# Applying the norm gain of the FFN input after the transposition, as one value per partition

**Profiler page.** The page is one execution under the profiler, slowest core; times in us unless marked ns, Lnnn a source line. Parts: engine busy times, 40 slices in busy tenths (PEclk is TensorE's granted clock), DMA queues, the critical chain, the costliest instruction groups (busy, mean ns, idle before and its releaser), DMA issues.

```text
span 369.6 us, 5307 instructions; the slowest of 8 cores (366.2 to 369.6 us)
## 1 busy us (share of the span) xinstructions
PE 353.5 (96%) x1918; PEld 298.6 (81%) x1918; DVE 294.5 (80%) x362; ACT 250.9 (68%) x365; POOL 51.5 (14%) x57
## 2 busy tenths in 40 slices
PE   8899999999999899999989999988899999999993
PEld 8799998888889789887778886766778888888872
DVE  2754836657768688877989999999999889999993
ACT  2556835545638798876786985854697777777761
POOL 1746800000322310000000051000210000000001
PEclk9999999999999999998999999999999999999998
DMA  5999934623344997857679999999999999999701
GB/s 132 340 298 328 315 125 140 184 78 86 113 172 85 268 336 231 276 171 227 233 220 246 327 313 336 343 317 346 319 321 343 326 320 336 336 327 313 295 1 57
DMA packets 26537, 91.29 MB, mean 247 GB/s; under 512 B 3656, under 2 KB 3912, under 8 KB 26504
## 3 DMA queue, kind: packets, MB, share of 16 engines
q1 hardware_dynamic: 25216, 87.26, 73.9%
q10 hardware_dynamic: 1296, 3.71, 3.6%
HBM read 88.07 MB, written 0.52 MB: 240 GB/s over the span
## 4 chain that ended last, share of the span: by engine, by line
PE 66%; DVE 18%; issue 5%; ACT 4%; DMA 4%; POOL 1%; SPq 0%; DVEq 0%; POOLq 0%; ACTq 0%
DVE w_lo L1068 11%; PE acc L1535 8%; PE acc L1541 8%; PE acc L1538 7%; PE acc L406 5%; PE acc L407 5%; PE acc L408 5%; PE wide L1518 3%; PE wide L1517 3%; PE wide L1523 3%; PE turn_ps L1648 2%; DMA x_in<-in_x_blocks 2%; ACT w_hi L845 2%; DMA raw<-in_weights 2%; PE acc L1598 2%
## 5 line engine op out<-in xcount | busy, mean ns | idle before, releaser
L1068 DVE TENSOR_TENSOR w_lo<-raw,w_hi 128x1024 fp32r<-128x1024 f32 x56 | 68.7, 1245 | 11.4 <-ACT w_hi L845 10.8
L1068 DVE TENSOR_TENSOR w_lo<-raw_keys,w_hi 128x1024 fp32r<-128x1024 f32 x50 | 61.3, 1250 | 4.0 <-ACT w_hi L845 3.2
L845 ACT ACTIVATE w_hi<-raw 128x1024 fp32r<-128x1024 f32 x56 | 57.6, 1055 | 1.7 <-PE pv_ps L1603 0.9
L845 ACT ACTIVATE w_hi<-raw_keys 128x1024 fp32r<-128x1024 f32 x50 | 51.2, 1053 | 1.0 <-PE acc L1541 1.0
L1068 DVE TENSOR_TENSOR w_lo<-raw_heads,w_hi 128x1024 fp32r<-128x1024 f32 x24 | 28.2, 1219 | 1.3 <-ACT w_hi L845 1.1
L1535 PE MATMUL acc<-w_hi,hT_hi 128*128 128x512 f32 x88 | 28.6, 406 | 0.0
L1541 PE MATMUL acc<-w_lo,hT_hi 128*128 128x512 f32 x88 | 27.6, 394 | 0.0
L1538 PE MATMUL acc<-w_hi,hT_lo 128*128 128x512 f32 x84 | 26.4, 396 | 0.0
L406 PE MATMUL acc<-xg,w_hi 128*128 128x512 f32 x64 | 25.4, 397 | 0.0
L407 PE MATMUL acc<-xg,w_hi 128*128 128x512 f32 x64 | 25.1, 393 | 0.0
L408 PE MATMUL acc<-xg,w_lo 128*128 128x512 f32 x64 | 25.1, 392 | 0.0
(11 more groups left out here) (261 smaller groups left out, 873.3 us busy)
## 6 DMA issues: line engine op xcount, KB each, us to landing
raw<-in_weights SPq DMA_DIRECT2D x56, 512.0 KB, 8.7
raw_keys<-in_weights SPq DMA_DIRECT2D x50, 512.0 KB, 17.3
raw_heads<-in_weights SPq DMA_DIRECT2D x24, 512.0 KB, 18.0
raw_tail<-in_weights SPq DMA_DIRECT2D x10, 512.0 KB, 17.8
raw<-in_x_rows SPq DMA_DIRECT2D x8, 512.0 KB, 13.1
x_in<-in_x_blocks SPq DMA_DIRECT2D x5, 512.0 KB, 13.2
x_in<-in_x_blocks SPq DMA_DIRECT2D x6, 256.0 KB, 9.5
gates<-in_b_branch ACTq DMA_DIRECT2D x3, 512.0 KB, 7.9
```

The lines of the kernel that those rows point to most:

```text
L845: act.activation(out, in_, ACT.Copy).then_inc(signal, 1)
L1068: dve.tensor_tensor(out, whole, f32(high), ALU.subtract).then_inc(signal, 1)
```

**Starting point.**

| what | value |
|---|---|
| median of 3 runs | 371.04 us (371.03 to 372.02) |
| the profiled execution | 371.67 us, span of its slowest core 369.6 us |
| busy share PE / DVE / ACT / POOL | 96% / 80% / 68% / 14% |
| busy in 215 to 260 us | PE 42.24, DVE 44.34, ACT 29.29, POOL 6.58 us; DMA share 1.00, 331 GB/s |
| busy in 275 to 360 us | PE 84.81, DVE 78.08, ACT 65.26 us; DMA share 0.87, 291 GB/s |
| GpSimd `x·g_ffn` (L1420), `g_mix·g_ffn` (L1422) | start 216.79 and 220.18 us, 3.31 and 3.28 us |
| load of `g_ffn_pre`, broadcast | 512 KB, issued at 191.2 us |
| ScalarE Identity with scale on 128x128 from PSUM (L847) | 0.371 us |
| VectorE waits in 190 to 262 us | 0.5 us, once, for ScalarE's `w_hi` |

**Task.**

```python
def rmsnorm(x, g):
    r = lax.rsqrt(jnp.mean(x * x, axis=-1, keepdims=True) + EPS)
    return (x * r) * g
...
x = x + rmsnorm(merged @ w_out, g_mix_post)
h = rmsnorm(x, g_ffn_pre)
a, c = jnp.split(h @ w_ffn_in, 2, axis=-1)
x = x + rmsnorm((jax.nn.silu(a) * c) @ w_ffn_out, g_ffn_post)
```

**Change tried.**

`g_ffn_pre` is loaded as 8 rows of 128 values, turned by one TensorE transposition into a tile `g_ffn` of 128x8 (one value per partition and block of columns), and applied when the turned rows are read from PSUM: four ScalarE activations with a scale and four VectorE operations for each half, each of 128 columns, where one of 512 columns stood on either engine. Both GpSimd products and the broadcast load go. `m·g_mix` now serves the turn and the residual, so the two `post_scaled` passes of VectorE go too. The last broadcast gain is loaded one step earlier.

```diff
@@ -69,7 +69,7 @@
 FOX_ORDER = (1, 0, 3, 2, 5, 4, 7, 6)
 UNITS = [("fox", h) for h in FOX_ORDER] + [("swa", kv) for kv in range(2)] + [("mem", 0)]
 BRANCHES = ("fox", "swa", "mem")
-GAINS = ("g_mix_post", "g_ffn_pre", "g_ffn_post")
+GAINS = ("g_mix_post", "g_ffn_post")
 
 SMALL = dict(ident=(0, 128), rope=(128, 384), sel=(384, 392), g_pre=(392, 400), g_mem=(400, 408))
...
@@ -370,7 +370,7 @@
                 softmax()
             if (u, n) == (10, 1):
                 self.add("out_split", 0)
-            if u == 9 and n >= 1:
+            if u == 9 and n in (1, 2):
                 self.add("load_gain", n - 1)
 
     def outputs(self, u):
...
@@ -478,7 +479,8 @@
     mem_rows = k_raw[:, 1, 0:N_MEM]
 
     queries.close()
-    gains = sb("gains", [P, 3, D])
+    gains = sb("gains", [P, len(GAINS), D])
+    g_ffn_rows = sb("g_ffn_rows", [P, HALF])[0:KD, 0:P]
     x_own = sb("x_own", [P, D])
     raw_tail = sb("raw_tail", [P, len(TAIL_FROM), PIECE])
...
@@ -992,6 +993,14 @@
                                                   turned_queries(n)[HD * odd:HD * (odd + 1), :, :], ACT.Copy)
                     last.then_inc(turn_hi, 1)
                     continue
+                if name.startswith("x1_"):
+                    act.wait_ge(g_ffn_ready, 1)
+                    for i in range(4):
+                        k = 4 * int(name[-1]) + i
+                        last = act.activation(hT_hi[:, k, :], turn_ps[:, n % 2, P * i:P * (i + 1)], ACT.Identity,
+                                              scale=g_ffn[:, k:k + 1])
+                    last.then_inc(turn_hi, 1)
+                    continue
                 target = turn_target(name)[0]
                 if name[0] == "p" and int(name[1:].split("_")[0]) >= 1:
                     act.wait_ge(pv_done, int(name[1:].split("_")[0]))
...
@@ -1007,6 +1016,8 @@
                     act.wait_ge(km_lo_done, 2)
                     act.wait_ge(turned, made("mq"))
                     act.dma_start(x_own[:], d["x_rows"][0]).then_inc(x_own_loaded, 16)
+                if n == 0:
+                    act.dma_start(g_ffn_rows, d["g_ffn_pre"].rearrange("a (k p) -> (a k) p", p=P)).then_inc(g_ffn_loaded, 16)
                 act.dma_start(gains[:, n, :], d[GAINS[n]][0:1, :].to_broadcast([P, D])).then_inc(gains_loaded, 16)
             elif kind == "mem":
                 t, = a
...
@@ -1042,6 +1053,8 @@
             elif kind == "residual":
 
                 act.activation(silu[:, 0, 0:1], minus_half[:], ACT.Silu)
+                act.wait_ge(g_ffn_turned, 1)
+                copy(g_ffn[:], pv_ps[:, 0:KD], g_ffn_ready)
             elif kind == "x1_square":
                 for h in range(2):
                     cut = slice(HALF * h, HALF * (h + 1))
...
@@ -1070,11 +1083,6 @@
         def scaled_low(out, whole, factor, high, signal):
             dve.scalar_tensor_tensor(out=out, in0=whole, scalar=factor, in1=f32(high),
                                      op0=ALU.mult, op1=ALU.subtract).then_inc(signal, 1)
-
-        def post_scaled(h, g):
-
-            cut = slice(HALF * h, HALF * (h + 1))
-            dve.tensor_tensor(x1[:, cut], bank(g), gains[:, 0, cut], ALU.mult).then_inc(acc_freed[g % ACC], 1)
 
         dve.memset(ones, 1.0).then_inc(ready, 1)
...
@@ -1246,6 +1254,15 @@
                                                  f32(fq_hi[own, odd::2, :]), ALU.subtract)
                     last.then_inc(turn_lo, 1)
                     continue
+                if name.startswith("x1_"):
+                    dve.wait_ge(g_ffn_ready, 1)
+                    for i in range(4):
+                        k = 4 * int(name[-1]) + i
+                        last = dve.scalar_tensor_tensor(out=hT_lo[:, k, :], in0=turn_ps[:, n % 2, P * i:P * (i + 1)],
+                                                        scalar=g_ffn[:, k:k + 1], in1=f32(hT_hi[:, k, :]),
+                                                        op0=ALU.mult, op1=ALU.subtract)
+                    last.then_inc(turn_lo, 1)
+                    continue
                 high, out = turn_target(name)
                 low(out, turn_result(n, name), high, turn_lo)
             elif kind == "fox_read":
...
@@ -1298,24 +1315,18 @@
 
                 h, g, w = a
                 dve.wait_ge(m_squared, h + 1)
-                dve.wait_ge(gains_merged, 1)
+                dve.wait_ge(gains_loaded, 16 * len(GAINS))
                 cut = slice(HALF * h, HALF * (h + 1))
-                dve.tensor_tensor(m_scaled[:, cut], bank(g), gains[:, 1, cut], ALU.mult).then_inc(m_scaled_done, 1)
-                if h == 0:
-                    post_scaled(h, g)
+                dve.tensor_tensor(m_scaled[:, cut], bank(g), gains[:, 0, cut], ALU.mult).then_inc(acc_freed[g % ACC], 1)
             elif kind == "residual":
-                ga, gb = a
                 dve.wait_ge(m_rooted, 1)
                 dve.tensor_scalar(root_diag, ident, stat[:, 4:5], None, ALU.mult).then_inc(rooted_diag, 1)
-                post_scaled(1, gb)
-                dve.wait_ge(*freed(ga))
                 dve.wait_ge(x_own_loaded, 16)
             elif kind == "x1":
                 h, = a
                 cut = slice(HALF * h, HALF * (h + 1))
-                if h == 1:
-                    dve.wait_ge(*freed(plan.residual[1]))
-                dve.scalar_tensor_tensor(out=x1[:, cut], in0=x1[:, cut], scalar=stat[:, 4:5], in1=x_own[:, cut],
+                dve.wait_ge(*freed(plan.residual[h]))
+                dve.scalar_tensor_tensor(out=x1[:, cut], in0=m_scaled[:, cut], scalar=stat[:, 4:5], in1=x_own[:, cut],
                                          op0=ALU.mult, op1=ALU.add).then_inc(x1_done, 1)
             elif kind == "hidden":
                 j, g, w = a
...
@@ -1329,7 +1340,7 @@
                 h, = a
                 cut = slice(HALF * h, HALF * (h + 1))
                 dve.wait_ge(y_squared, h + 1)
-                dve.tensor_tensor(part[:, cut], wide[:, h, :], gains[:, 2, cut], ALU.mult).then_inc(y_scaled, 1)
+                dve.tensor_tensor(part[:, cut], wide[:, h, :], gains[:, 1, cut], ALU.mult).then_inc(y_scaled, 1)
             elif kind == "finish":
                 dve.wait_ge(y_rooted, 1)
                 dve.wait_ge(y_scaled, 2)
...
@@ -1412,14 +1423,6 @@
                 t, = a
                 pool.wait_ge(mem_squared, t + 1)
                 root(mem_ssq[:, t:t + 1], mem_msq[:, t:t + 1], mem_rstd[:, t:t + 1], mem_meaned, t + 1, mem_rooted)
-            elif kind == "attention_read":
-
-                pool.wait_ge(out_lo_done, 2)
-                pool.wait_ge(x_own_loaded, 16)
-                pool.wait_ge(gains_loaded, 48)
-                pool.tensor_tensor(x_scaled_own, x_own[:], gains[:, 1, :], ALU.mult).then_inc(x_scaled_ahead, 1)
-                pool.wait_ge(x_scaled_ahead, 1)
-                pool.tensor_tensor(gains[:, 1, :], gains[:, 0, :], gains[:, 1, :], ALU.mult).then_inc(gains_merged, 1)
             elif kind == "residual":
                 root_of_halves(0, m_squared, m_meaned, m_rooted)
             elif kind == "x1_square":
...
@@ -1568,10 +1571,14 @@
                 h, = a
                 n = plan.turn_of[f"x1_{h}"]
                 pe.wait_ge(turn_lo, n - 1)
-                pe.wait_ge(x_scaled_ahead, 1)
+                pe.wait_ge(x_own_loaded, 16)
+                if h == 0:
+                    pe.wait_ge(g_ffn_loaded, 16)
+                    pe.wait_ge(pv_kept, len(UNITS))
+                    pe.transpose(pv_ps[:, 0:KD], g_ffn_rows, ident[0:KD, 0:KD]).then_inc(g_ffn_turned, 1)
                 for i in range(4):
                     at = P * (4 * h + i)
-                    pe.matmul(turn_ps[:, n % 2, P * i:P * (i + 1)], x_scaled_own[:, at:at + P], ident,
+                    pe.matmul(turn_ps[:, n % 2, P * i:P * (i + 1)], x_own[:, at:at + P], ident,
                               start=(i == 0), stop=False, skip_group_check=True)
             elif kind == "v":
                 i, pieces = a
...
@@ -1639,7 +1646,7 @@
                     pe.wait_ge(gate_dve, 3)
                 pe.wait_ge(*turn_needs(name))
                 if name.startswith("x1_"):
-                    pe.wait_ge(m_scaled_done, int(name[-1]) + 1)
+                    pe.wait_ge(*freed(plan.residual[int(name[-1])]))
                 for i, source in enumerate(turn_source(name)):
                     out = turn_ps[:, n % 2, P * i:P * (i + 1)]
                     if name.startswith("x1_"):
```

More of the change, by code:

```diff
@@ L457, in build_program @@
     minus_half = sb("minus_half", [P, 1])
+    g_ffn = sb("g_ffn", [P, KD])
     ssq, msq, rstd = (sb(n, [P, NB]) for n in ("ssq", "msq", "rstd"))
@@ L535, in build_program @@
     o = sb("o", [P, 2, HALF], F32, "right", late)
-    x_scaled_own = o[:].rearrange("p a n -> p (a n)")
     o_low = sb("o_low", [P, HALF], F32, "right", late)
@@ L597, in build_program @@
     x1_done, x1_squared, x1_meaned, x1_rooted = (sem(n) for n in ("x1_done", "x1_squared", "x1_meaned", "x1_rooted"))
```

(4 more changed lines are left out.)

**Outcome.** Run time stayed within half a per cent, down by 0.4%.

| | before | after |
|---|---|---|
| median of 22 runs each, taken together | 371.36 us | 370.21 us |
| ratio, 95% interval | | 0.996 (0.9947 to 0.9974) |
| span of the slowest core, profiled execution | 369.6 us | 368.4 us |
| mean span of the 8 cores | 367.9 us | 366.6 us |

The change makes the kernel 0.4% faster, about 1.5 us by the ratio (1.0 to 2.0); 2.3 us were forecast. The ratio compares only executions in which no group of cores ran at a lowered clock, while the medians take in all of them.

What follows compares the result with a forecast made beforehand. VectorE was taken to set the pace between 190 and 262 us, with TensorE waiting for its low weight halves. 371.0 less 2.7 plus 0.4 gave 368.7 us, between 367.3 and 370.6.

Steps and rivals of the forecast that it cites:

- a gain of 2.7 us: Around the two dropped GpSimd products: 3.8 us of VectorE time given back, of which 2.7 us was taken as gained.
- a loss of 0.4: Residual stage and third FFN piece together: 0.5 us saved at the diagonal, 0.6 and 0.3 us lost.
- VectorE sets the pace there, and each microsecond given back to it up to what TensorE waits is gained: Between 190 and 262 us: VectorE gets back 3.8 us; TensorE can take over its waits, 1.7 or about 3 us.
- The DMA engines are full, and part of the lead must come from one load less: DMA at 331 GB/s: one 0.5 MB broadcast less brings landings forward about 1.6 us; the rest comes from their lead.
- VectorE scales the diagonal 0.5 us sooner: Residual stage: factor ready at 265.37, diagonal scaled at 265.98; with two passes less it comes at once, 0.5 us saved.
- Four short copies cost 0.6 us ahead of the first FFN matmul: One 0.60 us copy becomes four of 128 columns at 0.37 each, overlapped about 1.2 us; 0.6 us lost.
- The low halves may delay the third FFN piece by 0.3 us: VectorE's low halves grow some 0.5 us each and may delay the split the third FFN piece needs by 0.3 us.
- The way to the other side: the weights land no earlier, and the short passes add over a microsecond: VectorE's lead ends in DMA waits; short copies and passes add over 1 us in the residual: 372.3 us; slower, chance 0.06.

**Why the prediction was right in its direction and too large in its size.**

The forecast was 368.7 us, 2.3 us less than before. Measured was a ratio of 0.996 (0.9947 to 0.9974), about 1.5 us less.

The main cause of the outcome: two GpSimd products of 128x1024, which had run against VectorE's weight splits (its subtractions of 128x1024 that give `w_lo`), are gone. That saves 3.2 us: from VectorE's last pass ahead of the first product to GpSimd's first operation of the first root it took 46.23 us before and 43.03 us after, on the mean of the 8 cores. With the two products alone put back into the changed kernel, the same stretch took 46.22 us and the kernel ran at 1.0063 of the time before. The change then loses 1.9 us of this in the stage behind: up to the diagonal it saves 0.59 us, up to the first FFN matmul it loses 0.55, and up to the turn of the first hidden block 1.96. The forecast was a gain of 2.7 us and a loss of 0.4. The gain was taken 0.5 us too low and the loss 1.5 us too low; the two misses partly cancel, and so far the nearness of the total is luck.

- *VectorE sets the pace there, and each microsecond given back to it up to what TensorE waits is gained.* The mechanism is right: on the slowest core VectorE was busy for 45.84 of the 46.50 us of that stretch before and for 42.18 of 43.03 us after. The limit was too low. On four cores, where the first product ran between two splits, VectorE got back 3.8 us (a pair of splits from 4.55 to 2.35 us, a single one from 2.77 to 1.21) and on the other four 3.2; the path got 3.5 and 2.9. The forecast took 2.7, since TensorE's waits came to 1.7 us, or about 3 by the late starts of its matmuls, and since it took DMA for a second limit. The Trainium skill ("SBUF — State Buffer", "SBUF: two separate sides") says that a VectorE operation with two SBUF inputs and a GpSimd operation that reads SBUF exclude each other on a shared port pair. By that rule, the traces agree: the splits have both inputs in SBUF, and a stretched one ends 1.07 or 1.08 us after GpSimd's product, which is nearly its whole own length (two in a row take 2.35 us), so it ran behind the product and not beside it. The pass `gates<-acc`, with an input from PSUM, keeps its 0.74 us beside the product.
- *The DMA engines are full, and part of the lead must come from one load less.* Wrong as a limit. With 448 KB of the load put back alone, the stretch took 42.91 us, no more than the 43.03 without it. At a DMA share of 1.00 nobody waited for data: the list of waits of the kernel before names no DMA in that stretch, and this could have been read before.
- *VectorE scales the diagonal 0.5 us sooner.* Right, 0.59 us: the diagonal starts 0.04 us behind the root where it had started 0.61 behind, with another VectorE pass of 0.68 us between.
- *Four short copies cost 0.6 us ahead of the first FFN matmul.* Right, 0.55 us (2.29 to 2.84).
- *The low halves may delay the third FFN piece by 0.3 us.* This is the step that failed; 1.96 us were lost up to the turn of the first hidden block. On the slowest core the third piece's product with `w_lo` starts 3.89 us behind the first FFN matmul instead of 3.34, so 0.55 us went where 0.3 was forecast. The rest is a wait of TensorE of 1.4 us for `u_nat`, the first hidden block that it has to turn, which the forecast had no term for. The root of the second norm needs a GpSimd operation on one value per partition. It took 1.0 us before, since VectorE happened to have a gap of 0.56 us right behind it; with the longer passes VectorE comes 0.9 us later to that place against the first FFN matmul (its two splits end at 5.0 instead of 4.1 us behind it), the gap closes, five splits run in a row, and the operation takes 4.01 us.
- *The way to the other side: the weights land no earlier, and the short passes add over a microsecond.* The short passes did cost that, 2.5 us with what they brought about; the weights were no limit.

Two runs show that last chain. With one copy and one subtraction for each half instead of four (the scale by the gain left out), the kernel ran at 0.990 (0.9881 to 0.9919) of the time before, GpSimd's operation took 1.01 us again, and it took 8.70 us from the first FFN matmul to the first hidden turn, as before the change. With the short passes kept and VectorE made to wait for the root behind the third split of the five, the operation fell from 4.01 to 1.74 us, ending with that third split, and TensorE's wait from 1.4 to 0.8 us. The time of that run, 0.9946 (0.9926 to 0.9967), isn't clear of the changed kernel's, so the size rests on its trace. What would take the other 0.8 us away without giving up the short passes was not tried. How the 1.96 us divide between ScalarE's four copies and VectorE's four passes is open too: they were only taken away together.

**What to carry to other kernels.**

Work on GpSimd beside VectorE operations with two SBUF inputs is not free because GpSimd is idle: two products, recorded with 6.6 to 7.7 us together, cost VectorE 3.2 to 3.8 us here. Where VectorE paces the kernel, look for its instructions that stretch while GpSimd runs. And when a change lengthens VectorE's work, look for every small GpSimd operation behind it and ask which gap of VectorE lets it through; here the gap that closed cost 1.4 us, and the later split of the third FFN piece 0.55.

**What was unexpected of the hardware.**

A GpSimd operation of 128x1 was not let in between two subtractions of VectorE: it ended with the whole unbroken series, 4.01 us where it had been 1.01. That is so on all 8 cores. The first root's operation shows it too, in both kernels: it took 1.79 us and ended with the series of splits (before the change at 264.32 us, the series at 264.26). VectorE's passes with an input from PSUM did not hold GpSimd: the operation at 261.52 us in the changed kernel took 0.26 us while VectorE multiplied `acc` by the gain.

The rule of the Trainium skill ("SBUF — State Buffer", "SBUF: two separate sides") speaks of the pair being held for the whole instruction. Here GpSimd's small operation waited for more than one: it began during the second split of five and ended behind the fifth, though these followed each other without a gap.

It is not so every time. In the kernel before, the first product of 128x1024 came during the first of two splits that follow each other without a gap. On cores 3, 5, 6 and 7 it ran between them (3.31 us on the slowest core, while the second split took 3.42); on the other four cores it ended only 2.3 us behind the pair (4.46 us). With the two products put back into the changed kernel, it was cores 0, 2, 3 and 7 on which it ran between. What decides this is open.
